# A direct gather for the first expert job, filler products, and the second scan kept in PSUM, in a one-core encoder layer

**Profile.** One profiled execution on the slowest core, in us unless ns is written; L12 is line 12 of the kernel. 1 busy time (PEld: TensorE's weight loads), 2 busy tenths in 40 slices (PEclk: granted clock), 3 DMA queues, 4 the chain that ended last, 5 costly groups with the idle time before them and its releaser, 6 DMA issues.

```text
span 1291.7 us, 16702 instructions
## 1 busy us (share of the span) xinstructions
PE 1225.0 (95%) x6772; PEld 641.7 (50%) x6772; DVE 427.0 (33%) x902; ACT 342.3 (27%) x516; POOL 258.5 (20%) x121
## 2 busy tenths in 40 slices
PE   7999999999989999999999999999999999999997
PEld 6999999999943333333333333333333333333332
DVE  6999699543332111122111121111111112111112
ACT  6675597455321111111111111111111111111101
POOL 5998576987300000000000000000000000000000
PEclk9999999999989999999999999999999999999999
DMA  6765444774789999999999999999999999999995
GB/s 235 207 197 190 163 145 150 256 249 134 311 351 429 428 402 430 428 428 428 428 428 429 429 428 428 428 429 428 429 428 429 428 428 429 428 429 428 429 428 225
DMA packets 88459, 463.49 MB, mean 359 GB/s; under 512 B 9378, under 2 KB 62754, under 8 KB 63714
## 3 DMA queue, kind: packets, MB, share of 16 engines
q1 hardware_dynamic: 87986, 461.65, 87.8%
q10 hardware_dynamic: 432, 1.26, 0.3%
HBM read 461.84 MB, written 1.05 MB: 358 GB/s over the span
## 4 chain that ended last, share of the span: by engine, by line
PE 62%; DMA 24%; DVE 10%; ACT 3%; issue 1%; SPq 0%; DVEq 0%; ACTq 0%
PE bank L1027 23%; PE bank L808 18%; DMA after_val<-in_exp_w_up 13%; PE bank L1050 12%; DMA ring<-in_exp_w_up 11%; PE y_ps L990 2%; PE bank L1040 1%; DVE sig L1469 1%; DVE sig L1472 1%; DVE sig L1466 1%; DVE sig L1467 1%; ACT lru_a L735 1%; PE bank L970 1%; PE bank L778 1%; PE bank L984 1%
## 5 line engine op out<-in xcount | busy, mean ns | idle before, releaser
L1027 PE MATMUL bank<-ring,lru_a 128*64 128x512 f32 x1248 | 279.3, 597 | 23.1 <-DMA ring<-in_exp_w_up 19.2
L479 POOL TENSOR_TENSOR w_lo<-ring,w_hi 128x1024 fp32r<-128x1024 f32 x104 | 252.6, 2459 | 83.1 <-ACT w_hi L497 59.1
L1027 PEld LDWEIGHTS bank<-ring,lru_a 128*64 128x64 f32 x1248 | 87.9, 137 | 205.4 <-issue 161.8
L1466 DVE TENSOR_SCALAR sig<-bank 128x512 f32<-128x512 f32 x32 | 22.1, 691 | 477.9 <-PE bank L1027 477.9
L808 PE MATMUL bank<-x_hi,w_hi 128*128 128x256 f32 x512 | 143.9, 281 | 3.1 <-DVE h_lo L1100 1.7
L1050 PE MATMUL bank<-ring,lru_a 128*64 128x512 f32 x656 | 145.9, 595 | 0.0
L743 ACT ACTIVATE sg<-sig 128x512 f32<-128x512 f32 x32 | 20.2, 630 | 473.1 <-DVE sig L1466 473.1
L808 PE MATMUL bank<-x_hi,w_lo 128*128 128x256 f32 x512 | 142.9, 279 | 0.0
L808 PE MATMUL bank<-h_lo,w_hi 128*128 128x256 f32 x448 | 125.6, 280 | 0.0
L808 PEld LDWEIGHTS bank<-x_hi,w_hi 128*128 128x128 f32 x512 | 96.3, 188 | 4.7 <-issue 2.6
L748 ACT ACTIVATE lru_a<-bank 128x512 f32<-128x512 f32 x32 | 19.2, 599 | 297.9 <-PE bank L1050 297.9
(11 more groups left out here) (277 smaller groups left out, 1485.2 us busy)
## 6 DMA issues: line engine op xcount, KB each, us to landing
ring<-in_exp_w_up SPq DMA_DIRECT2D x78, 2048.0 KB, 31.8
ring<-in_exp_w_down SPq DMA_DIRECT2D x41, 2048.0 KB, 35.2
after_glu<-in_exp_w_up SPq DMA_DIRECT2D x16, 2048.0 KB, 30.8
after_xT<-in_exp_w_up SPq DMA_DIRECT2D x16, 2048.0 KB, 31.9
after_val<-in_exp_w_up SPq DMA_DIRECT2D x16, 2048.0 KB, 33.3
ring<-in_w_in SPq DMA_DIRECT2D x24, 1024.0 KB, 5.2
after_glu<-in_exp_w_down SPq DMA_DIRECT2D x8, 2048.0 KB, 35.0
after_xT<-in_exp_w_down SPq DMA_DIRECT2D x7, 2048.0 KB, 35.3
```

The lines of the kernel that those rows point to most:

```text
L479: pool.tensor_tensor(w_lo[n % PRE_SLOTS][:, ks, :], pre_slot[n % PRE_SLOTS][:, ks, :], w_hi(n)[:, ks, :], ALU.subtract).then_inc(w_lo_read ...
L1027: last = nc.tensor.matmul(dst[CAP * half:CAP * (half + 1), :], xg[:, k % 4, CAP * (k // 4):CAP * (k // 4 + 1)], w[:, 2 * F * row + col + 5 ...
L1466: nc.vector.tensor_scalar(gc, bank_g[:], LIMIT, None, ALU.min).then_inc(gclip_ready, 1)
```

**Old kernel.**

| | before |
|---|---|
| median of 3 runs | 1291.85 us (1291.34 to 1294.58) |
| the profiled execution | 1293.56 us, span 1291.7 us |
| TensorE busy | 1225.0 us (95%) |
| VectorE busy | 427.0 us (33%) |
| ScalarE busy | 342.3 us (27%) |
| GpSimd busy | 258.5 us (20%) |
| HBM read | 461.84 MB |
| chain that ended last | TensorE 62%, DMA 24%, VectorE 10%, ScalarE 3% |

**Task.**

```python
# x, mem: (1, 256, 1024) f32, 32 experts, each token uses 4
h = rms_norm(x, norm_mix_g)
y_a = (rg_lru_bidirectional(xc, ...) * gelu(g_rnn)) @ w_rnn_out   # hs[0] + flip(hs[1]): the two scans are summed
y_b = silu(layer_norm(conv31(glu), ...)) @ w_conf_out
x = x + (sigmoid(g_a) * y_a + sigmoid(g_b) * y_b) @ w_out
x = x + cross_attention(rms_norm(x), rms_norm(mem))               # 4 heads, 256 keys
h = rms_norm(x, norm_ffn_g)
top_val, top_idx = top_k(h @ router_w + router_b, 4)              # gate = softmax(top_val)
# for each expert e, over the tokens that chose it:
gu = h[tok] @ exp_w_up[e] + exp_b_up[e]
y[tok] += (clamped_swiglu(gu) @ exp_w_down[e] + exp_b_down[e]) * gate
return rms_norm(x + y, final_norm_g)
```

**Patch.** For the first job alone, the tokens are gathered straight into the transposed layout: the tokens are the stationary operand and the one-hot matrix the moving one, in 16 products of 64 columns; there is no copy and no transpose between. Later jobs gather as before. Six products that nobody reads stand before the wait for the router's mask, and five before the wait for the one-hot matrix. The products that put the residual into `y_ps` become transposes, and the bias product of the router stands before the last of them. The second direction's scan writes over its own input in PSUM, and the sum reads it there. ScalarE computes eight of the recurrence's sigmoids before, and no longer after, it splits one weight chunk.

```diff
             a.wait_ge(glu_ready, 4)
             merge_gate("ga", 0)
+            lru_sigmoids(0, (0, 1))
             split_after("ga", 0)
-            lru_sigmoids(0, (0, 1))
...
-                a.wait_ge(gathered, n)
+                a.wait_ge(gathered, n - 1)
                 a.activation(xtok, bank_x[:], ACT.Copy).then_inc(xtok_ready, 1)
...
-            copy_tokens(1)
             copy_xg(1)
...
                         last = nc.tensor.matmul(y_ps[:, t, k * P:(k + 1) * P], xT[:, k, t * P:(t + 1) * P], ident[:],
-                                                start=k % 4 == 0, stop=False, skip_group_check=True)
+                                                start=k % 4 == 0, stop=False, is_transpose=True,
+                                                skip_group_check=True)
...
-            set_out(3).then_inc(product, 1)
             dst = product_bank("logit")
-
             nc.tensor.matmul(dst[:, TT * P:TT * P + NE], ones[0:1, :], rb_row[:], start=True,
                              stop=True).then_inc(chunk_used, USED_BASE)
+            set_out(3).then_inc(product, 1)
...
             dst = product_bank("rank")
+
+            for i in range(6):
+                nc.tensor.matmul(dst[:, 256:256 + P], ones[:], ident[:], start=True, stop=True)
             pe.wait_ge(mask_ready, 1)
...
-                pe.wait_ge(xtok_ready, n)
+                pe.wait_ge(xtok_ready, n - 1)
...
             pe.wait_ge(htok_ready, 4)
+            for i in range(5):
+                nc.tensor.matmul(bank_x[:, 0:P], ones[:], ident[:], start=True, stop=True)
             pe.wait_ge(pick_ready, 1)
-            gather()
+
+            for t in range(TT):
+                for half in range(2):
+                    for c in range(4):
+                        at = c * P + CAP * half
+                        last = nc.tensor.matmul(bank_x[:, at:at + CAP],
+                                                mixed(h_tok[:, t, 512 * half:512 * (half + 1)], c, UP_ROWS),
+                                                pick[:, t, :], start=t + half + c == 0, stop=t == TT - 1,
+                                                skip_group_check=True)
+            last.then_inc(xgT_done, 1)
...
-            transpose_tokens(1)
-
...
-                        dst, c, u = (lru_t if d else lru_h)[:, m, :], lru_a[:, m, :], scan_in[i][:, m % 2, :]
+
+                        c, u = lru_a[:, m, :], scan_in[i][:, m % 2, :]
+                        dst = u if d else lru_h[:, m, :]
...
-                    step(nc.vector.tensor_tensor(scan_in[i], lru_h[:, pr, :], lru_t[:, pr, :], ALU.add))
+                    step(nc.vector.tensor_tensor(scan_in[i], lru_h[:, pr, :], scan_in[i], ALU.add))
...
-                v.wait_ge(gathered, j + 1)
+                v.wait_ge(xgT_done, j + 1)
```

**Estimate beforehand.** The weight stream was taken to bound the kernel once it runs without a break; 5.8 us for its hole, 0.5 for the last loads and 3.3 upstream sum to 9.6 us, so 1282.5 us, between 1279.5 and 1286.0.

**Effect.** The edit saved 0.66% of the run time.

The changed kernel took 1284.12 us (median of 4, 1283.48 to 1284.77) against 1292.31 us (4 runs of the kernel before on the same chip): the ratio is 0.9934, 95% interval 0.9923 to 0.9946, so 7.0 to 10.0 us less, 8.2 by the medians. The profiled executions took 1293.56 and 1284.23 us, with spans of 1291.7 and 1282.5 us, 9.2 us apart. The profiled execution of the kernel before lay 1.2 us above the median of its four runs, so differences read from the two traces come out about 1 us larger than the medians.

The account below looks back on a forecast made before the run.

Parts of the forecast that it names:

- The direct gather: On the first job's path, gather, copy and transposes, 5.5 us with waits, become 32 passes of 1.9 us: 3.6 less.
- the fillers: Before the first job, a clock of 1.00 instead of 0.67 saves 0.6 us on rank products, 1.2 on the first job's.
- the scan: Upstream, four sums save VectorE some 3 us and TensorE recovers its 2.3 us of waiting for lru_lo.
- a hole that closes only in part: Case in which the weight stream's gap before the first job partly remains: time near 1286 us.
- the weight stream sets the end: From the second job on weight loads set the pace: 29.4 us per 12.58 MB against TensorE's 27.2 us.
- the hole: Weight stream at 370 to 390 us, 226 and 383 GB/s: 5.8 us of lost transfer, expected to close.
- some 7 us would be won on the path to the first job: Gather, clock and transposes together bring the first job 7 us, more than the 5.8 us of lost transfer.
- the surplus: What the first job's path gains, 7 us, beyond the 5.8 us of lost transfer was expected to be lost.
- Eight sigmoids ahead of a weight split: Upstream on ScalarE, banks come free 1.9 us sooner; of TensorE's 1.4 us wait 1.0 us counted.
- the residual put into PSUM by transposes: Before the first job, eight passes into y_ps become four transposes; all sixteen save 1.8 us.
- earlier last loads: The transposes into y_ps also pull the last loads some 0.5 us forward, counted as a separate gain.
- what lies upstream: TensorE's chain from 231.77 us on: 2.3 us from lru_lo waits and 1.0 from the sigmoids shift everything by 3.3.

**Why the time fell as forecast, and which step of the forecast failed.**

In this kernel the first ten loads of expert weights are issued as places come free, and the eleventh waits until the first expert job has used its first chunk. The main cause, outright: this eleventh load, the first that must wait for the first expert job, is issued 9.24 us earlier (378.87 to 369.63 us), and from that issue on the stream of weights runs without a break, 912.8 us before and 912.9 us after, so the end comes 9.2 us earlier (spans of 1291.7 and 1282.5 us; the medians are 8.2 us apart). Four parts bring it, as read from the traces: filler products that hold TensorE's clock, 4.1 us; the second scan kept in PSUM, 2.9; transposes in place of products, 1.5; sigmoids ahead of a weight split, 1.3. The direct gather takes 0.6 us back: 4.1 + 2.9 + 1.5 + 1.3 - 0.6 = 9.2. Put alone into the kernel before, the fillers gave 3.5 us by the medians, the scan 2.9, transposes and sigmoids together 2.3: 8.7 us, against 8.2 for the whole change.

- The time. The forecast was 1282.5 us, between 1279.5 and 1286.0; measured were 1284.12 us, a ratio of 0.9934 (0.9923 to 0.9946), inside the range. The forecast also had 1286 for a hole that closes only in part, and a part was left: 385 GB/s from 370 to 380 us, 1.0 us of transfer.
- That the weight stream sets the end, and that the idle stretch before the first job is its one hole, was right. Put at 5.8 us, the hole is worth about 5.5: counted from where the weight stream resumes after a pause during the attention, the span's end fell from 949.2 us to 943.8 in a kernel with the old gather put back and the router's mask made earlier, whose stream dips least. The change itself got 4.8 of them, from 949.2 to 944.4.
- The direct gather was the step that failed. It was to save 3.6 us, at 1.9 us for the whole: 60 ns for each of 32 passes, from transposes whose moving operand has twice the columns. It took 3.98 us at the full clock, 124 ns a pass. With the old gather put back and all else kept, the path from the gather to the first job was 4.07 us and not 4.68, and the time 1284.09 us. The columns of the moving operand do not set the time of such a pass: with a stationary operand of 128 x 128, passes with 32, 64 and 128 moving columns took 110, 124 and 110 ns. What was left out is the stationary operand: a pass that streams 64 columns still loads 128, and the weight loads were busy for all of the 3.93 us from 361.27 to 365.20 us. The Trainium skill, TensorE: Matmul & The Clock Gate, section LDWEIGHTS (loading the stationary operand), says that a load takes the number of its columns over 1.2, in ns, which is 107 ns for 128 columns. By that rule 32 passes are 3.4 us at least, as an estimate; the trace, with 124 ns, is near it at the full clock; at half the clock a pass took 221 ns, twice as much.
- The fillers were sized low, at 1.8 us: 0.6 for the router's rank products (which number the tokens of each expert) and 1.2 for the first job's products with its first chunk. The rank products had nothing to gain: they took 1.3 us in both kernels, at a granted clock of 1.00 from 364 to 366 us in the kernel before. Its gather ran wholly at 0.50, from 367.17 to 370.89 us. Put alone into the kernel before they gave 1289.50 us, 3.5 us less, and 4.1 us between the tenth and the eleventh load. The old gather's product went from 3.69 to 1.96 us, its transposes from 1.13 to 0.75, the first chunk's products from 4.95 to 3.65, and the small ones before the first chunk did the rest. Booked under the direct gather, most of this was credited to the wrong part. Without its fillers the changed kernel took 4.7 us more (1288.83 us): the granted clock was 0.50 from 360 to 370 us, the 1.2 GHz level, after TensorE had twice stood idle for 1.72 and 1.39 us. The Trainium skill, TensorE: Matmul & The Clock Gate, section What's actually happening, says that the throttled state is the default and activity releases it; these runs agree, with 0.50 without fillers and 1.00 with them. The runs of the kernel before point the same way: the 10 of 33 with a mean granted clock of 0.996 or 0.997 had a median of 1291.5 us, the 23 with 0.994 or 0.995 one of 1293.2 us.
- The two parts hang together. Without fillers the way from the tenth to the eleventh load was 18.2 us with the direct gather and 15.9 to 16.1 us with the old one, so at the low clock the direct gather costs some 2 us, and with the fillers 0.6.
- That some 7 us would be won on the path to the first job, more than the hole, and the surplus lost, was wrong in size and right in kind. The path gave 5.0 us, 3.5 between the tenth and the eleventh load and 1.5 by the transposes, and no surplus came up: the end stayed 912.8 to 912.9 us behind the eleventh load. The limit lies close behind. With the old gather and an earlier mask the eleventh load followed the tenth after 10.6 us instead of 12.6, and the end was 914.2 us behind it instead of 912.9: about 1.3 us were lost there.
- The scan. Keeping the second scan in PSUM was to save VectorE some 3 us and TensorE its waits. Four sums of 1626 ns became 685 ns, and TensorE's two waits for the low part of the result (2.3 us together) went with them; forecast 2.3, found 2.9, as TensorE's weight loads stood idle for 2.9 us from 225 to 236 us before, and for none with the scan kept in PSUM. Alone it gave 1290.05 us against 1292.98. Why the sum was slow: both its inputs lay in SBUF while GpSimd ran its own subtractions back to back, 2.66 us each. A VectorE subtraction that also has both inputs in SBUF, over 2048 elements, took 2.29 us with GpSimd idle, 1.1 ns an element, where the sum took 3.2. The Trainium skill, SBUF — State Buffer, section Who interferes with whom, says that a VectorE instruction with at most one SBUF input, outside the two-port modes, does not contend with GpSimd; the 685 ns agree. The contention was read from the traces and not tried by itself.
- Eight sigmoids ahead of a weight split on ScalarE gave 1.3 us where 1.0 was counted, the residual put into PSUM by transposes 1.5 where 1.8 was. The transposes themselves saved 1.85 us; but the router's bias product, moved ahead of the last of them, now stands on the path for 0.33 us, where before it lay in a wait for VectorE. The further 0.5 us that the forecast counted for earlier last loads is no gain of its own: those loads are issued earlier by the same transposes. Together, alone in the kernel before, they gave 1290.81 us against 1293.13, with the eleventh load 3.0 us earlier.
- So the sum came out near the mark in part by luck. The forecast counted 6.3 us for the hole and the last loads, where the path gave 5.0, and 3.3 us for what lies upstream, where 4.2 came: 9.6 against 9.2 us in the traces, and 8.2 by the medians. That the gather failed hardly showed, because the forecast let the hole cap the 7 us of the path, and because the clock's share, 4.1 us where 1.8 was counted, made up 2.3 of the 4.2 us by which the gather fell short of its 3.6.

**What to carry to other kernels.**

Where a long stream of loads sets the end, look for the first load that waits for a computation, and measure a change by when that load is issued; it tells parts of a microsecond that medians cannot. Stop when the stream has no dip left, for what is saved after that is lost. Before TensorE's short work behind a chain of small VectorE steps is rewritten, fill the waits with cheap products and look at the granted clock: here that gave the whole gain of that stretch, and the direct gather gave none.

**What the runs showed of the hardware that was not expected.**

- An f32 pass with a 128 x 128 stationary operand and 64 moving columns took 124 ns at the full clock (3.98 us for 32) and 221 ns at half of it (7.06 us), so half the moving columns bought nothing over the 110 ns of a transpose of 128 columns; a pass with 32 moving columns took 110 ns too.
- Two waits of TensorE, 1.72 and 1.39 us with 1.3 us of small products between, went with a clock of 0.50; with the fillers the first wait was 0.3 us, the second none, and the clock stayed at 1.00.
- A VectorE sum over 512 elements a partition with two inputs in SBUF took 1.2 to 2.2 us beside a busy GpSimd, and 0.69 us with one of them in PSUM.
